# From the seventh quad of expert weights on, GpSimd subtracts the first of a quad's four low halves and VectorE the other three

## The chip, the cores and the metric

One core of one Trainium2 chip runs the whole computation in one launch. The metric is the device time of one execution in microseconds, and the time of a kernel is the median of its runs. Engines are named as the profile names them: PE (TensorE), DVE (VectorE), ACT (ScalarE), POOL (GpSimd) and SP (the queue that issues the weight transfers).

## The reference

512 latent tokens and 256 context tokens of width 1024 pass two transformer layers (windowed attention, gated linear attention), and the 512 latent tokens then pass a third block: attention and a state space model side by side, and a mixture of experts. Only the end of that last part is touched by the change:

```python
def hierarchical_moe(h, w_group_router, group_bias, w_expert_router, expert_bias, w_e_gate, w_e_up, w_e_down):
    ...
    a = jnp.einsum('td,edf->tef', ht, w_e_gate)
    u = jnp.einsum('td,edf->tef', ht, w_e_up)
    hid = jax.nn.silu(a) * u * gates[:, :, None]
    out = hid.reshape(t, N_EXPERTS * D_EXPERT) @ w_e_down.reshape(N_EXPERTS * D_EXPERT, d)
    return out.reshape(bsz, l, d)
```

There are 16 experts in 4 groups, and a token uses 2 experts of one group, so `gates` is zero elsewhere. All of it is float32.

## The kernel before, in words

A float32 product is made of three products of a faster kind: each operand is split into a high half (rounded, type float32r) and a low half (what the rounding left), and PE adds high times high, high times low and low times high (`three`, lines 638 to 640). Splitting a tile of weights takes two steps: ACT copies it rounded (the high), and DVE subtracts the high from the tile (the low).

The expert stage begins after 2355 us of 2659. Tokens are sorted by their expert group into 7 cells of 128 tokens, and each cell is multiplied with the weights of its group, 24 tiles of 128x1024 float32 (512 KB each) streamed from memory. Four tiles make a quad: a cell has four quads of gate and up weights (kinds 0 to 3, one expert each) and two of down weights (kinds 4 and 5). There are 42 quads. `QUADS` gives their order: a cell's kinds 0 and 1, then kinds 4 and 5 of the cell before, then its kinds 2 and 3. Quads are counted from 0 here, so the seventh is quad 6.

What happens to quad i:

- SP issues the transfer of its tiles j = 4i to 4i+3 into `MRAW`, a ring of 8 tile slots, and waits before each until the tile that lay in the slot has been read by the last of its readers (semaphore `expert_taken`, line 1059).
- ACT makes the four highs (`expert_high`, line 2330) into `MW0` or `MW1`, taken in turn by quad. It may write quad i only when PE has finished quad i-2, which used the same buffer.
- DVE makes the four lows (`expert_low`, line 3276) one by one, each when its high is done (semaphore `weight_high`, in the code `hi_done`).
- PE waits for all four lows and multiplies: 8 blocks of 128 features times the three products, 24 matmuls of 512 columns (`quad`), into one of four PSUM banks.
- ACT and DVE take the result out (`quad_left`): for kinds 0 to 3 a sigmoid (line 2354) and two DVE products (lines 3284 and 3289), for kinds 4 and 5 a high copy (line 2357) and a DVE subtraction (line 3296). Once a cell the hidden values are transposed by PE (`turn`) and split (lines 2364 and 3303). These DVE ops read one operand in PSUM.

The order of each engine is written out by hand: in step i of the loop over quads ACT and DVE first take out quad i-1, then make the highs and lows of quad i+1.

POOL has work at two places. Beside the state space model (from 1969 us to 2198 us) it makes small products and sums of matrices (lines 1093 to 1099). Early in the expert stage it makes seven selection matrices `SELT` of 128x512 (line 1108); these are needed only at the very end. Line 3071 is a DVE subtraction or sum in the state space part, from two tiles in SBUF, which runs beside POOL's small ops.

Of the kernel before, what the change touches and what calls it, by code (L numbers as in the profile page):

```python
# [15 lines left out]
F32 = mybir.dt.float32  # L16
FR = mybir.dt.float32r
I32 = mybir.dt.int32
ALU = mybir.AluOpType
# [22 lines left out]
ERING = 8  # L42
# [178 lines left out]
def backbone_kernel(nc, a, out_d):  # L221
# [5 lines left out]
    DENSE_SPLITS = sum(kinds[:NRING])  # L227


    QUADS = []  # L230
# [3 lines left out]
    with ctx:  # L234
        sem_cache = {}

        def sem(name):
            if name not in sem_cache:
                sem_cache[name] = ctx.enter_context(nc.semaphore(name))
            return sem_cache[name]  # L240

        def sb(stack, name, shape, dt=F32):
            return stack.enter_context(nc.sbuf_tensor(name, shape, dt))
# [32 lines left out]
        with ExitStack() as s11:  # L276
            MRAW = sb(s11, "MRAW", [P, ERING, TILE])
# [121 lines left out]
        def MW(i, low):  # L399

            return (MW0, MW1)[i % 2][:, low, :, :]
# [5 lines left out]
        def PV(i):  # L407

            return SSMP[:, i, :]
# [111 lines left out]
        def CM(i):  # L521
            return TQ[:, i // 2, LAT + P * (i % 2):LAT + P * (i % 2) + P]
# [23 lines left out]
        hi_done = sem("weight_high")  # L546
# [33 lines left out]
        ROUTE_LOGITS, ROUTE_GROUP, ROUTE_CELLS, ROUTE_EXPERT, ROUTE_GATES = ROUTE_STEPS  # L580
        TOKEN_GROUPS = 16
        GATHER_GROUPS = 32
        expert_landed = raw_full + [sem(f"expert_landed{i}") for i in range(RING, ERING)]


# [50 lines left out]
        def three(pe, out, ah, al, bh, bl, first, last):  # L636

            pe.matmul(out, al, bh, start=first, stop=False)  # L638
            pe.matmul(out, ah, bh, start=False, stop=False)  # L639
            return pe.matmul(out, ah, bl, start=False, stop=last)  # L640
# [169 lines left out]
        def norm_wait(e, nm, step, count):  # L810
            e.wait_ge(sem("norm_" + step), norm_count(nm, step, count))
# [216 lines left out]
        @block.sync  # L1028
        def _(sp):
            sp.dma_start(COND[:, :, :], a["cond"]).then_inc(sem("cond_landed"), 16)  # L1030
            sp.dma_start(VECS[:, :], a["vec"]).then_inc(loads, 16)
            sp.dma_start(CONST[:, :], a["const"]).then_inc(loads, 16)
            sp.dma_start(ROWS[:, :], a["row"]).then_inc(loads, 16)
            for i in range(RING):
                sp.dma_start(RAW[:, i, :], a["stream"][i]).then_inc(raw_full[i], 16)
            for k in range(KT):
                sp.dma_start(X[:, k, :], a["x"][:, k, :]).then_inc(sem(f"x_landed{k // 4}"), 16)
            rounds = NRING // RING
            with sp.Fori(1, rounds) as r:
                for i in range(RING):  # L1040
                    sp.wait_ge(raw_done[i], r)
                    sp.dma_start(RAW[:, i, :], a["stream"][bass.ds(r * RING + i, 1)].rearrange("o p n -> (o p) n")
                                 ).then_inc(raw_full[i], 16)
            for t in range(RING * rounds, NRING):
                sp.wait_ge(raw_done[t % RING], t // RING)
                sp.dma_start(RAW[:, t % RING, :], a["stream"][t]).then_inc(raw_full[t % RING], 16)


            sp.wait_ge(sem("route"), ROUTE_CELLS)
            group_of = [sp.value_load(GROUP_OF[0:1, c:c + 1], min_val=0, max_val=EXPERT_GROUPS - 1) for c in range(CELLS)]  # L1050
            for i in range(RING):
                sp.wait_ge(raw_done[i], RING_USES[i])
            for i, (c, kind) in enumerate(QUADS):
                for t in range(4):
                    j = 4 * i + t
                    if j == RING:
                        sp.wait_ge(mm_done, DENSE_GROUPS)
                    if j >= ERING:
                        sp.wait_ge(sem("expert_taken"), j - ERING + 1)
                    tile = a["stream"][bass.ds(group_of[c] * GROUP_TILES + (NRING + 4 * kind + t), 1)]  # L1060
                    sp.dma_start(MRAW[:, j % ERING, :], tile.rearrange("o p n -> (o p) n")).then_inc(expert_landed[j % ERING], 16)

            for k in range(KT):
                sp.wait_ge(sem("quad_read"), len(QUADS) + k + 1)
                sp.dma_start(out_d[:, k, :], X[:, k, 0:LAT]).then_inc(sem("stored"), 16)
            sp.wait_ge(sem("stored"), 16 * KT)


        @block.gpsimd
        def _(pool):  # L1070
            pool.memset(EPSV[:, :], EPS).then_inc(sem("eps_set"), 1)
            pool.memset(QUARTER[:, 0:1], TWO_PI / 4.0)
            pool.memset(QUARTER[:, 1:2], 1.5 * 2.0 ** 23).then_inc(sem("eps_set"), 1)
            pool.memset(VF[:, :, :, HD:2 * HD], 1.0).then_inc(sem("eps_set"), 1)

            norm_wait(pool, "post0", "x", 2 * KT)
            for k in range(KT):
                pool.memset(Y[:, k, :], 0.0).then_inc(sem("y_zero"), 1)

            norm_wait(pool, "post2", "x", 2 * KT)  # L1080
            for k in range(KT):
                pool.memset(Y[:, k, 0:LAT], 0.0).then_inc(sem("y_zero"), 1)


            pool.wait_ge(sem("ssm_prep"), SSM_PREP)

            def outputs_scaled(i):

                pool.wait_ge(sem(f"ssm_mats{i % 2}"), 16 * (i // 2 + 1))
                if i:  # L1090
                    pool.wait_ge(sem("ssm_out"), i)
                for c, f in ((0, 11), (1, 5)):
                    pool.tensor_scalar(TQ[:, 0:2, LAT + c * P:LAT + (c + 1) * P], MATS[:, i % 2, 2:4, :],
                                       PV(f)[:, i:i + 1], None, ALU.mult).then_inc(sem("c_steps"), 1)
                pool.wait_ge(sem("c_steps"), 2 * i + 2)
                pool.tensor_tensor(CM(0), CM(0), CM(3), ALU.add).then_inc(sem("ssm_c"), 1)
                pool.tensor_tensor(CM(2), CM(1), CM(2), ALU.subtract).then_inc(sem("ssm_c"), 1)
                pool.wait_ge(sem("ssm_c"), 3 * i + 1)
                pool.tensor_scalar(CM(3), CM(0), -1.0, None, ALU.mult).then_inc(sem("ssm_c"), 1)

            for i in range(16):
                outputs_scaled(i)


            pool.wait_ge(sem("route_exp"), 3)
            pool.wait_ge(sem("router_made"), 5)
            for c in range(CELLS):
                pool.tensor_scalar(SELT[:, c, :], DROW, SLOT[:, c:c + 1], None, ALU.is_equal).then_inc(sem("slots_picked"), 1)

        @block.tensor  # L1110
        def _(pe):
# [546 lines left out]

            def quad(i, c, kind):

                pe.wait_ge(sem("expert_taken"), 4 * i + 4)
                if i >= BANKS:
                    pe.wait_ge(sem("quad_read"), i - BANKS + 1)
                if kind >= 4:
                    pe.wait_ge(sem("turned_low"), 2 * c + 2)
                out = DP[:, i % BANKS, :].rearrange("p (a n) -> p a n", n=P)
                for k in range(KT):
                    xh, xl = (G[:, h, c, k, :] if kind < 4 else HT[:, h, k, :] for h in range(2))
                    wh, wl = (MW(i, h)[:, :, k * P:(k + 1) * P] for h in range(2))
                    last = three(pe, out, xh, xl, wh, wl, k == 0, k == KT - 1)  # L1670
                last.then_inc(sem("quad_made"), 1)
# [11 lines left out]
            for i, (c, kind) in enumerate(QUADS):  # L1683
                if kind == 4 and c == CELLS - 1:
                    turn(c)
                quad(i, c, kind)
                if kind == 0 and c:
                    turn(c - 1)
# [692 lines left out]
        def _(dve):  # L2381
# [217 lines left out]
            for it in range(MLP_STEPS):  # L2599
# [14 lines left out]
                for t in range(2 * KT):  # L2614
# [5 lines left out]
                    for c in range(2):  # L2620
                        i = 2 * t + c
# [500 lines left out]
            for t in range(2):  # L3122
                split_low(dve, nxt)
                for jj in range(2):
                    j = 2 * t + jj
# [146 lines left out]
            def expert_low(i, t):  # L3272

                j = 4 * i + t
                dve.wait_ge(hi_done, DENSE_SPLITS + j + 1)
                dve.tensor_tensor(MW(i, 1)[:, t, :], MRAW[:, j % ERING, :], MW(i, 0)[:, t, :].bitcast(F32), ALU.subtract  # L3276
                                  ).then_inc(sem("expert_taken"), 1)
# [27 lines left out]
            for t in range(4):  # L3305
                expert_low(0, t)
# [114 lines left out]
```

## Time and profile before

| | |
|---|---|
| median of 3 runs | 2665.66 us (2662.23 to 2670.85) |
| the profiled execution, its own time | 2661.2 us |
| its span in the trace | 2659.2 us |
| PE busy | 2456.0 us, 92% |
| DVE busy | 1689.5 us, 64% |
| ACT busy | 1088.2 us, 41% |
| POOL busy | 94.3 us, 4% |
| lows of expert tiles on DVE (line 3276) | 168, 196.4 us |
| highs of expert tiles on ACT (line 2330) | 168, 163.9 us |
| mean granted clock of PE over the span | 0.97 of full speed |

The profile is of one execution. Its shares are means over stages that differ: in the expert stage the transfers move about 340 GB/s, over the whole span 104 GB/s. Matmuls are pipelined, so a matmul's recorded duration is longer than the distance to the next one.

### The profile page before, as it was taken

What the parts mean: (1) busy time and instruction counts of PE and PEld (TensorE: products, weight loads), DVE (VectorE), ACT (ScalarE), POOL (GpSimd) and SP (SyncE); (2) the same over time, 40 slices, a digit from 0 to 9 for tenths busy, and PEclk for the clock granted to TensorE, in tenths of its full rate; (3) what the DMA queues carried; (4) which work ended last, traced back from release to release, by engine and by line L of the source; (5) the groups of instructions that cost most, each with busy time, mean ns of one, the idle gap of its engine ahead of it and who ended that gap; (6) DMA issues with size and microseconds to landing.
All of it is one profiled execution on the core that took longest, in us unless ns stands there. A gap on an engine that the chain in (4) does not pass through costs nothing. (4 is left out here: it accounts for less than half of the span.)

```text
span 2659.2 us, 32740 instructions
## 1 busy us (share of the span) xinstructions
PE 2456.0 (92%) x12252; PEld 2029.1 (76%) x12252; DVE 1689.5 (64%) x2738; ACT 1088.2 (41%) x1739; POOL 94.3 (4%) x111
## 2 busy tenths in 40 slices
PE   6969899899999998899998899998889999899998
PEld 5865558699999997687776788887766667677776
DVE  7667778775646466655553634446347997569994
ACT  4424443431212133423333422334446663377773
POOL 0000000000000000000000000000001330020000
PEclk8989999899999999999999999998999999999999
DMA  7220004133323332011111222222211222159993
GB/s 254 89 85 1 0 1 166 49 127 127 127 96 127 103 127 87 17 48 48 42 39 48 71 96 100 99 96 79 76 64 44 72 68 71 41 200 343 342 338 137
DMA packets 78131, 275.62 MB, mean 104 GB/s; under 512 B 8800, under 2 KB 9312, under 8 KB 77856
## 3 DMA queue, kind: packets, MB, share of 16 engines
q1 hardware_dynamic: 74016, 265.74, 28.6%
q10 hardware_dynamic: 3968, 7.88, 1.0%
q8 instruction: 97, 1.59, 0.3%
q14 instruction: 50, 0.41, 0.1%
HBM read 271.49 MB, written 2.10 MB: 103 GB/s over the span
## 5 line engine op out<-in xcount | busy, mean ns | idle before, releaser
L638 PE MATMUL DP<-HH,WL 128*128 128x384 f32 (+2 forms) x1408 | 517.7, 368 | 28.9 <-DVE WL L631 21.8
L640 PE MATMUL DP<-HL,WH 128*128 128x384 f32 (+2 forms) x1408 | 504.3, 358 | 0.0
L639 PE MATMUL DP<-HH,WH 128*128 128x384 f32 (+2 forms) x1408 | 504.3, 358 | 0.0
L631 DVE TENSOR_TENSOR WL<-RAW,WH 128x1024 fp32r<-128x1024 f32 x230 | 280.9, 1224 | 217.4 <-ACT WH L604 210.8
L638 PE MATMUL DP<-A,WL 128*128 128x384 f32 (+2 forms) x1072 | 382.0, 356 | 22.6 <-issue 8.3
L639 PE MATMUL DP<-A,WH 128*128 128x384 f32 (+2 forms) x1072 | 378.9, 353 | 0.0
L640 PE MATMUL DP<-A,WH 128*128 128x384 f32 (+2 forms) x1072 | 378.6, 353 | 0.0
L604 ACT ACTIVATE WH<-RAW 128x1024 fp32r<-128x1024 f32 x230 | 241.2, 1051 | 291.5 <-PE DP L640 211.8
L638 PEld LDWEIGHTS DP<-HH,WL 128*128 128x128 f32 x1408 | 267.5, 190 | 67.8 <-DVE WL L631 32.6
L639 PEld LDWEIGHTS DP<-HH,WH 128*128 128x128 f32 x1408 | 267.4, 190 | 29.4 <-issue 5.5
L640 PEld LDWEIGHTS DP<-HL,WH 128*128 128x128 f32 x1408 | 267.1, 190 | 25.5
L638 PEld LDWEIGHTS DP<-A,WL 128*128 128x128 f32 x1072 | 204.1, 190 | 43.1 <-issue 14.7
L768 DVE SCALAR_TENSOR_TENSOR MPROD<-RAW,COND 128x1024 f32<-128x1024 f32 x180 | 220.1, 1223 | 13.2 <-DMA RAW<-in_stream 6.1
L639 PEld LDWEIGHTS DP<-A,WH 128*128 128x128 f32 x1072 | 204.4, 191 | 16.5 <-issue 0.5
L640 PEld LDWEIGHTS DP<-A,WH 128*128 128x128 f32 x1072 | 204.0, 190 | 16.5
L3276 DVE TENSOR_TENSOR MW<-MRAW,MW 128x1024 fp32r<-128x1024 f32 x168 | 196.4, 1230 | 17.9 <-ACT MW L2330 17.7
L2330 ACT ACTIVATE MW<-MRAW 128x1024 fp32r<-128x1024 f32 x168 | 163.9, 1052 | 0.0
L638 PE MATMUL DP<-WH,HL 128*128 128x256 f32 x304 | 93.0, 306 | 18.3 <-issue 17.3
L2611 DVE TENSOR_TENSOR Y<-DP,Y 128x384 f32<-128x384 f32 (+2 forms) x64 | 35.2, 555 | 111.9 <-PE DP L640 111.9
L1898 ACT ACTIVATE SQ<-TQ 128x384 f32<-128x384 f32 (+2 forms) x64 | 33.6, 525 | 163.2 <-DVE TQ L2632 163.2
L638 PE MATMUL DP<-MW,G 128*128 128x512 f32 x224 | 89.7, 400 | 9.3 <-DVE MW L3276 9.2
L1827 ACT ACTIVATE PT<-XP 128x512 f32<-128x512 f32 x88 | 50.9, 593 | 98.8 <-PE XP L1205 54.6
(416 smaller groups left out, 3885.1 us busy)
## 6 DMA issues: line engine op xcount, KB each, us to landing
RAW<-in_stream SPq DMA_DIRECT2D x326, 512.0 KB, 3.3
MRAW<-in_stream SPq DMA_DIRECT2D x168, 512.0 KB, 5.4
MATS<-in_ssm ACTq DMA_DIRECT2D x16, 256.0 KB, 2.6
X<-in_x SPq DMA_DIRECT2D x8, 384.0 KB, 9.9
BW<-in_rel ACTq DMA_DIRECT2D x4, 512.0 KB, 3.4
out<-X SPq DMA_DIRECT2D x8, 256.0 KB, 2.0
COND<-in_cond SPq DMA_DIRECT2D x1, 1024.0 KB, 4.9
CONST<-in_const SPq DMA_DIRECT2D x1, 256.0 KB, 4.9
```

What stands on the lines that cost most here:

```text
L604: act.activation(WH[:, nxt.d % WRING, :], RAW[:, nxt.u % RING, :], ACT.Copy).then_inc(hi_done, 1)
L631: dve.tensor_tensor(WL[:, w, :], RAW[:, nxt.u % RING, :], WH[:, w, :].bitcast(F32), ALU.subtract).then_inc(raw_done[nxt.u % RING], 1)
L638: pe.matmul(out, al, bh, start=first, stop=False)
L639: pe.matmul(out, ah, bh, start=False, stop=False)
L640: return pe.matmul(out, ah, bl, start=False, stop=last)
L768: dve.scalar_tensor_tensor(MPROD[:, :], RAW[:, at.u % RING, :], 1.0, COND[:, s, :], ALU.mult, ALU.mult, accum_out=MODT[:, col, s:s + 1]).t ...
L1827: act.activation(PT[:, s % PT_RING, :], XP[:, s % 2, :], ACT.Exp).then_inc(sem("exponentials"), 1)
L1898: act.activation(SQ[:, i % 2, 0:b0 - a0], r, ACT.Square)
L2330: act.activation(MW(i, 0)[:, t, :], MRAW[:, j % ERING, :], ACT.Copy).then_inc(hi_done, 1)
L2611: dve.tensor_tensor(y, DP[:, bank(at), 0:b0 - a0], y, ALU.add).then_inc(bank_free[bank(at)], 1)
L3276: dve.tensor_tensor(MW(i, 1)[:, t, :], MRAW[:, j % ERING, :], MW(i, 0)[:, t, :].bitcast(F32), ALU.subtract).then_inc(sem("expert_taken"), 1)
```

## The change

From quad 6 on, the low of a quad's first tile (j = 4i) is subtracted by POOL, with a semaphore of its own, `expert_taken_beside`. DVE makes the lows of the other three. SP and PE wait on the semaphore that belongs to the tile. Quads 0 to 5 stay as they are, since POOL is then at its selection matrices. Arithmetic and data are the same.

```diff
@@ -580,6 +580,19 @@
+        BESIDE = 6
+
+        def beside(j):
+
+            return j % 4 == 0 and j // 4 >= BESIDE
+
+        def wait_taken(e, j):
+
+            if beside(j):
+                e.wait_ge(sem("expert_taken_beside"), j // 4 - BESIDE + 1)
+            else:
+                e.wait_ge(sem("expert_taken"), sum(not beside(i) for i in range(j + 1)))
+
@@ -1056,7 +1069,7 @@
                     if j >= ERING:
-                        sp.wait_ge(sem("expert_taken"), j - ERING + 1)
+                        wait_taken(sp, j - ERING)
@@ -1106,6 +1119,11 @@
+            for i in range(BESIDE, len(QUADS)):
+                pool.wait_ge(hi_done, DENSE_SPLITS + 4 * i + 1)
+                pool.tensor_tensor(MW(i, 1)[:, 0, :], MRAW[:, 4 * i % ERING, :], MW(i, 0)[:, 0, :].bitcast(F32), ALU.subtract
+                                   ).then_inc(sem("expert_taken_beside"), 1)
@@ -1658,7 +1676,8 @@
-                pe.wait_ge(sem("expert_taken"), 4 * i + 4)
+                wait_taken(pe, 4 * i)
+                wait_taken(pe, 4 * i + 3)
@@ -3272,6 +3291,8 @@
                 j = 4 * i + t
+                if beside(j):
+                    return
```

In DVE's order, from the split of cell 0's hidden values (`HT`) on, that is quads 6 and 7 with what is taken out between them. Before:

```order
L3303 TENSOR_TENSOR HT<-XP,HT 128x512 [waits turned_high] x2
L3276 TENSOR_TENSOR MW0<-MRAW,MW0 128x1024 [waits weight_high] x4
L3284 SCALAR_TENSOR_TENSOR TQ<-DP,GSLOT,TQ 128x256 [waits expert_sigmoid]
L3289 TENSOR_TENSOR TQ<-DP,TQ 128x256 [waits expert_weighed]
L3276 TENSOR_TENSOR MW1<-MRAW,MW1 128x1024 [waits weight_high] x4
```

And now (line 3276 has become 3297, the others move by 21 too):

```order
L3324 TENSOR_TENSOR HT<-XP,HT 128x512 [waits turned_high] x2
L3297 TENSOR_TENSOR MW0<-MRAW,MW0 128x1024 [waits weight_high] x3
L3305 SCALAR_TENSOR_TENSOR TQ<-DP,GSLOT,TQ 128x256 [waits expert_sigmoid]
L3310 TENSOR_TENSOR TQ<-DP,TQ 128x256 [waits expert_weighed]
L3297 TENSOR_TENSOR MW1<-MRAW,MW1 128x1024 [waits weight_high] x3
```

One subtraction of four is gone from each quad; nothing else on DVE has moved. POOL's order at its end, where the selections were the last of its work, is now:

```order
L1112 TENSOR_SCALAR TQ<-TQ 128x128 [waits ssm_c]
L1121 TENSOR_SCALAR SELT<-TR,SLOT 128x512 [waits router_made,route_exp]
L1121 TENSOR_SCALAR SELT<-TR,SLOT 128x512 x6
L1125 TENSOR_TENSOR MW0<-MRAW,MW0 128x1024 [waits weight_high]
L1125 TENSOR_TENSOR MW1<-MRAW,MW1 128x1024 [waits weight_high]
L1125 TENSOR_TENSOR MW0<-MRAW,MW0 128x1024 [waits weight_high]
```

Behind the selections stand 36 subtractions (three are shown), one a quad, each behind the first high of its quad.

## Rows read from the trace of the kernel before

**Rows 1.** One line of the kernel, the lows on DVE
```profile
L3276 DVE TENSOR_TENSOR MW<-MRAW,MW x168: 1210/1219/1643, 2356.6 to 2621.1; 128x1024 fp32r<-128x1024 f32 x168
```
**Rows 2.** Busy time in windows: five cells of six quads, and two of them
```profile
core 0: us, PE busy (x) PEld busy (x) DVE busy (x) ACT busy (x) POOL busy (x), PEclk, DMA share, GB/s
2399.64:2584.22 184.58, 172.73 (x762) 138.03 (x761) 167.88 (x182) 132.80 (x161) 0.00 (x0) 1.00 0.94 343
2399.64:2436.49 36.85, 34.49 (x154) 27.56 (x153) 33.57 (x38) 26.55 (x33) 0.00 (x0) 1.00 0.95 344
...
2510.35:2547.29 36.94, 34.57 (x154) 27.63 (x153) 33.58 (x38) 26.57 (x33) 0.00 (x0) 1.00 0.93 344
```
**Rows 3.** Waits in these five cells: total us, times, longest us
```profile
ACT TQ L2354 <- PE DP L640: 33.8, 20, 2.3
...
PE DP L638 <- DVE MW L3276: 11.9, 15, 0.9
DVE TQ L3284 <- ACT TQ L2354: 8.1, 10, 0.9
...
DVE MW L3276 <- ACT MW L2330: 2.3, 10, 0.3
```
**Rows 4.** The chain that ended last: start us, us, what
```profile
2496.95 0.24 PE DP L640
...
2497.50 1.07 ACT MW L2330
...
2498.59 4.64 DVE MW L3276 x4
...
2503.28 0.50 PE DP L638
...
2508.79 0.24 PE DP L640
```
**Rows 5.** Timeline of ACT and DVE: start us, us, instruction, [idle before]
```profile
2485.63 3.90 ACT L2330 ACTIVATE MW<-MRAW 128x1024 fp32r<-128x1024 f32 x4
...
2486.72 4.63 DVE L3276 TENSOR_TENSOR MW<-MRAW,MW 128x1024 fp32r<-128x1024 f32 x4 [0.26 <-ACT MW L2330]
...
2498.59 3.50 DVE L3276 TENSOR_TENSOR MW<-MRAW,MW 128x1024 fp32r<-128x1024 f32 x3
```
**Rows 6.** Timeline of DVE and POOL in the state space part; last line 3071
```profile
2031.75 1.29 DVE L3071 TENSOR_TENSOR TQ<-PR 128x512 f32<-128x512 f32 x2
...
2042.32 0.94 DVE L3071 TENSOR_TENSOR TQ<-PR 128x512 f32<-128x512 f32 x1
...
2041.23 0.93 POOL L1093 TENSOR_SCALAR TQ<-MATS,SSMP 128x256 f32<-128x256 f32 x1
2042.25 0.46 POOL L1096 TENSOR_TENSOR TQ<-TQ 128x128 f32<-128x128 f32 x1
2042.67 0.91 POOL L1097 TENSOR_TENSOR TQ<-TQ 128x128 f32<-128x128 f32 x1
...
L3071 DVE TENSOR_TENSOR TQ<-PR x32: 684/941/948, 2031.8 to 2195.7; 128x512 f32<-128x512 f32 x32
```
**Rows 7.** Timeline of POOL's selections, of DVE and ACT beside them
```profile
2368.84 1.58 POOL L1108 TENSOR_SCALAR SELT<-TR,SLOT 128x512 fp32r<-128x512 f32 x1 [170.50 <-PE XP L1653]
2370.39 2.70 POOL L1108 TENSOR_SCALAR SELT<-TR,SLOT 128x512 fp32r<-128x512 f32 x1
2385.30 2.71 POOL L1108 TENSOR_SCALAR SELT<-TR,SLOT 128x512 fp32r<-128x512 f32 x1
...
2368.96 1.64 DVE L3276 TENSOR_TENSOR MW<-MRAW,MW 128x1024 fp32r<-128x1024 f32 x1
...
2399.76 1.06 ACT L2330 ACTIVATE MW<-MRAW 128x1024 fp32r<-128x1024 f32 x1
```
**Rows 8.** Transfers of expert tiles, from issue to landing
```profile
DMA to landing us min/median/max: 3.1/5.4/9.0
```
**Rows 9.** Busy time in a later window, columns as in rows 2
```profile
2600.00:2625.00 25.00, 21.01 (x94) 16.63 (x94) 20.35 (x22) 14.74 (x19) 0.00 (x0) 1.00 0.48 176
```

## What the change is predicted to do

> **What bounds the kernel now.** I went from the coarse to the fine. The page first: the span is 2659.2 us and the profiled execution took 2661.2 us, 2.0 us of which lie outside the span. The changed line makes the low half of an expert tile, which happens 168 times, all of them in the last eighth of the run [rows 1]. The change touches the last 36 of its 42 quads. Next the windows over that stage: it repeats in cells of six quads, and five full cells take 36.85 to 36.94 us each [rows 2]. In a cell PE is busy 34.5 us, DVE 33.6, ACT 26.6, GpSimd 0, and the DMA engines stand at 94%. Three resources look full, so shares don't decide; waits do. In those five cells no row of the view names a DMA as what was waited for: PE's one wait is for the DVE lows (11.9 us at 15 places), ACT waits for PE, DVE for ACT [rows 3]. The chain of waits then shows the loop. A quad's matmuls run from 2503.28 to 2509.03 (5.75 us). The quad two later uses the same weight buffer, so ACT may make its first high only when these are done, and DVE's lows follow it. Read at the turn before: PE ends at 2497.19, ACT starts the first high at 2497.50 (1.07 us, to 2498.57), DVE makes four lows from 2498.59 (4.64 us), PE starts at 2503.28, 0.04 us later [rows 4]. That loop spans two quads, so it is passed 3 times a cell, and 36.93 / 3 = 12.3 us a turn. The four lows are 4.66 us of it (2498.57, the end of the first high, to 2503.23).
>
> **The change, part by part.** For quads 6 to 41 one low of four leaves DVE for GpSimd; the ops queued behind are unchanged. The loop through the even quads passes the lows of quads 6, 8, ... 40, which is 18 turns (the two interleaved loops run side by side, so it is 18 and not 36).
>
> Removed on DVE: one low per quad. Four lows take 4.64 us and three take 3.50 [rows 4, 5], so 1.14 us a quad. But DVE cannot simply start earlier. Its first low is now tile 1, whose high ends 0.95 us after that of tile 0 (four highs take 3.90 us and one 1.06: 2.84 / 3) [rows 5, 7]. Without anything else the three lows would be ready at 0.97 + 3.50 = 4.47 us after the first high, against 4.66 now: 0.19 us gained a turn, 18 x 0.19 = 3.4 us. That is all that the change can give, since ACT's highs set the start.
>
> Added on GpSimd: one two-input subtraction of 128x1024 a quad. Its start lies 0.09 us after what it waits for, going by the first small subtraction (2041.23 + 0.93 to 2042.25) [rows 6]. The trace has no such op of 1024 elements, only of 128: 0.46 us alone, and 0.42 from start to start (2042.25 to 2042.67) [rows 6]. Upper end for its length: 8 x 0.42 = 3.4 us; lower end: two operands at the rate of the one-operand row below, 1.7 us. Either way it is done before DVE's third low, so its own length would be hidden.
>
> What isn't hidden is what it does to DVE. DVE's subtraction L3071 reads two tiles in SBUF, as the lows do. Before GpSimd joins in, two of them take 1.29 us together, and the shortest of all 32 took 0.684; beside a GpSimd op of 128 elements and two operands one takes 0.94, and 0.941 is the median of the 32 [rows 6]. So DVE stood still for 0.26 us while GpSimd read 2 x 128 elements. The second place is the lows themselves: with GpSimd's selection op (512 elements, one operand) started 0.12 us ahead, a low took 1.64 us instead of 1.22 [rows 1, 7], a loss of 0.42 us, though the GpSimd op lasted 1.58. The loss goes with what GpSimd reads: 0.42 / 512 = 0.82 ns per element for one operand, 0.26 / 128 = 2.0 ns for a pair. For 1024 pairs I take 8 x 0.26 = 2.1 us, from the row of the same kind of op. Low end: 2 x 1024 x 0.82 ns = 1.7 us. High end of this reading: the DVE op started 0.07 us after the GpSimd op, so the reading may last 0.33 us, and 8 x 0.33 = 2.6.
>
> The Trainium skill (SBUF — State Buffer, "Who interferes with whom") says that a DVE instruction with two SBUF inputs contends with a GpSimd instruction that reads SBUF, and that whoever starts first blocks the other fully; the trace agrees that DVE stops, by the 0.94 us against 0.68. It also says that the pair is held for the whole instruction, and there the trace differs: 0.42 us lost beside an op of 1.58. The Trainium skill (GPSIMD Engine Reference, "Elementwise — side-by-side cycle accounting") gives 4497 ns for a two-input op of 2048 elements; half of it, 2.25 us, is an estimate of the hold by that page, which would make the sum below 21 us instead of 18.
>
> Who is first? In every even quad of the loop DVE has finished the lows of the quad before when ACT ends the first high (in the row it waits 0.26 us for it) [rows 5], and it can ask again only 0.95 us later. So GpSimd is always first. Per turn: 0.08 us start, 2.1 us hold, three lows 3.50 = 5.68 us after the first high, against 4.66: **+1.02 us**. In the turn with DVE's HT ops (they read one operand in PSUM) the first low comes 0.1 us after the first high as well, so it is the same. 18 x 1.02 = **18.4 us**. The odd quads are delayed alike and have their slack beside the even ones.
>
> At no cost: SP now waits for the GpSimd low before it refills tile 0's slot. That low is done about 2.4 us after the first high ends, 3.5 after it starts, instead of 2.3. A tile lands 5.4 us after issue in the median, 9.0 at most [rows 8], and is wanted when the slot comes round two quads later: 3.5 + 9.0 = 12.5 us at worst, against a turn that has grown to 13.3, so 0.8 us to spare. The next refills wait behind it on SP, but DVE's lows free their slots later still. PE's extra wait ends before the old one. GpSimd has nothing else here; its seven selections end at 2388.0, before quad 6's first high at 2399.76 [rows 7].
>
> Sum: 2661.2 + 18.4 = 2679.6 us for the profiled execution. That execution lies 4.5 us under the median of the runs shown, 2665.66; on the median it is **2684 us**, 0.7% slower. Anything within 0.3% (8 us) is no difference that a measurement of this kernel tells.
>
> **Rivals.**
> - *GpSimd holds DVE for its whole op, or loses its turn first.* For it: GpSimd's later selections took 2.70 us where the first took 1.58 [rows 7], so it does queue behind a low and then blocks the next. If the hold is 3.4 us, a turn costs 0.08 + 3.4 + 3.50 - 4.66 = 2.3 us and the whole 42 us: 2708. (The Trainium skill's rule above, held for the whole instruction, is this rival.) A low of the quad before still in flight would add 1.14 to a turn of 1.02, 39 us in all. Against: the 0.42 us of loss beside 1.58, and the gap of 0.95 us in which DVE asks for nothing.
> - *DVE isn't held up.* Place: the first low after each first high; it decides if a long low and a long GpSimd op share the port without loss. Then -3.4 us: 2662. For it only DVE's 91% in the cells (relief should help); against it [rows 6, 7], the loss at two places and with two kinds of GpSimd op.
> - *The hold is shorter than 1.7 us*, because long ops read ahead better than 128 elements show. Below a hold of 1.08 us (4.66 - 3.50 - 0.08) there is no loss at all; 1.4 us costs 0.32 a turn, 6 us: 2671.
>
> One thing I looked at and left out: PE would be busy 34.5 us of 40.0, 86%. Its granted clock stays at 1.00, the upper level of 2.4 GHz, in a stretch with 84% of busy time (21.01 of 25) [rows 9], so I add nothing for a slower clock.
>
> **Chances and range.** Forecast (hold 1.7 to 2.6 us) 0.66; whole-op hold or lost turn 0.14; no hold-up 0.12; hold under 1.7 us 0.08. The hold of 1.7 us gives 0.62 x 18 = 11 us, 2677; 2.6 us gives 1.52 x 18 = 27 us, 2693. The range takes those, half of the short-hold case below and part of the long one above, and the scatter of the runs: 2669 to 2703. Slower by over 0.3%: 0.66 + 0.14 + half of the 0.08, less a point for scatter: 0.83. Same: no hold-up and the other half, 0.14. Faster by over 0.3% needs 8 us and the most that there is to gain is 3.4: 0.03.
>
> **What would show it.** In the profile after: cells of six quads at about 40.0 us instead of 36.93; GpSimd's new op starting 0.1 us after each first high; the first of DVE's three lows about 2.4 us long (1.22 + 2.18 - 0.97), the other two 1.22; PE's wait for the lows up by about 1 us a turn; DVE's busy time a cell near 34 us although a quarter of its lows are gone (6.8 us taken off, 6 x 1.21 of standing still put on); quads 0 to 5 unchanged. The mechanism is wrong if the first low stays at 1.22 us, the size if it is far from 2.4. A wait of ACT for a landing would show that the refill isn't free.

## The result, and the profile after

| | before | after |
|---|---|---|
| median, runs side by side | 2664.64 us (2662.23 to 2670.85) | 2691.9 us (2691.32 to 2693.1) |
| ratio | | 1.0101 (95% interval 1.0088 to 1.0114) |
| span of the profiled execution | 2659.2 us | 2690.5 us |

The kernel is 1.0% slower, 27 us by the medians. The forecast was 2684 us with a range of 2669 to 2703. The profiled executions differ by 31.3 us, but 3.8 of these lie ahead of the expert stage: its first high starts at 2355.49 in the one and at 2359.28 in the other. Quad 6's first high follows 44.3 us later in both. All that the change does comes behind it.

The new op, from the views of one line. Between the slashes stand the shortest, the median and the longest duration in ns:

```profile
L1125 POOL TENSOR_TENSOR MW<-MRAW,MW x36: 2389/2419/2862, 2404.8 to 2647.5; 128x1024 fp32r<-128x1024 f32 x36
...
L3297 DVE TENSOR_TENSOR MW<-MRAW,MW x132: 1209/1213/2775, 2360.4 to 2652.0; 128x1024 fp32r<-128x1024 f32 x132
```

The median of DVE's lows has hardly moved, 1.21 us against 1.22 in [rows 1], but the longest takes 2.78 us against 1.64. The timeline says which are long. ACT, GpSimd and DVE in one even quad:

```profile
2500.96 1.05 ACT L2349 ACTIVATE MW<-MRAW 128x1024 fp32r<-128x1024 f32 x1
...
2502.09 2.41 POOL L1125 TENSOR_TENSOR MW<-MRAW,MW 128x1024 fp32r<-128x1024 f32 x1 [5.21 <-ACT MW L2349]
...
2502.99 2.59 DVE L3297 TENSOR_TENSOR MW<-MRAW,MW 128x1024 fp32r<-128x1024 f32 x1 [1.20 <-ACT MW L2349]
2502.99 4.86 DVE L3297 TENSOR_TENSOR MW<-MRAW,MW 128x1024 fp32r<-128x1024 f32 x3 [1.20 <-ACT MW L2349]
```

GpSimd starts 0.08 us after the first high, DVE's first low 0.90 us after GpSimd, and it takes 2.59 us instead of 1.22. Its own 1.22 us taken off the end, DVE was held until 2504.36, 2.27 us after GpSimd's start. Three lows took 3.50 us in [rows 5] and take 4.86 here. The lows are ready 0.98 + 4.86 = 5.84 us after the first high, against 4.66 in [rows 4]: 1.18 us a turn.

The busy time by cell answers to [rows 2]:

```profile
core 0: us, PE busy (x) PEld busy (x) DVE busy (x) ACT busy (x) POOL busy (x), PEclk, DMA share, GB/s
2447.26:2487.70 40.44, 34.70 (x154) 27.48 (x153) 34.94 (x31) 26.56 (x34) 14.94 (x6) 1.00 0.88 309
2403.61:2447.26 43.65, 37.56 (x154) 29.96 (x153) 35.08 (x31) 26.54 (x33) 15.27 (x6) 0.92 0.83 294
2568.60:2610.62 42.02, 36.12 (x154) 28.75 (x153) 35.08 (x31) 26.55 (x33) 15.08 (x6) 0.96 0.86 302
```

The first row is the usual cell: 40.44 us instead of 36.93, 3 x 1.17 more. DVE is busy 34.9 us, more than the 33.6 before, with a quarter of its lows gone: time in which it stands still counts as busy. The other two rows show what was not expected. Their PE clock is 0.92 and 0.96. It fell to its lower level of 1.2 GHz for 3.4 us twice in the one cell and once in the other, and once more at 2647.3, behind the five full cells; before, it was 1.00 through all of this stage. Each fall costs 1.6 us (42.02 - 40.44, or half of 43.65 - 40.44).

The sum: 18 turns x 1.17 = 21.1 us, four falls x 1.6 = 6.4, together 27.5, against 31.3 - 3.8 = 27.5 in the two profiles and 27.3 in the medians. The fourth fall lies in no full cell, and its price is taken from the other three.

What the waits call this has changed. In [rows 3] PE waited for the DVE lows. Now PE waits on two semaphores, and the view puts it down to "issue", as does the chain, in which DVE's lows have nearly vanished:

```profile
PE DP L651 <- issue: 17.2, 9, 2.1
...
DVE MW L3297 <- ACT MW L2349: 9.6, 12, 1.2
```
```profile
2505.83 0.23 PE DP L653
2506.06 1.90 issue
2507.95 0.47 PE DP L651
```

The first is for three cells (2447.26 to 2568.60), the second is a piece of the chain. 2507.95 is 0.10 us after the end of DVE's third low (2502.99 + 4.86), so the 1.90 us are still a wait for DVE, though no name says so.

### The profile page after: what moved, and what is told of

Its sections match the earlier page's. It is cut to its first block and busy times, and to the rows that moved or that the text cites. A ratio compares the mean times of both kernels' runs of the same rounds, so it can differ in the third digit from the quotient of the medians.

```text
span 2690.5 us, 32758 instructions
## 1 busy us (share of the span) xinstructions
PE 2466.2 (92%) x12252; PEld 2037.2 (76%) x12252; DVE 1697.9 (63%) x2702; ACT 1088.3 (40%) x1739; POOL 186.4 (7%) x147
## 5 line engine op out<-in xcount | busy, mean ns | idle before, releaser
L3297 DVE TENSOR_TENSOR MW<-MRAW,MW 128x1024 fp32r<-128x1024 f32 x132 | 205.0, 1604 | 34.9 <-ACT MW L2349 34.9
L1125 POOL TENSOR_TENSOR MW<-MRAW,MW 128x1024 fp32r<-128x1024 f32 x36 | 90.1, 2503 | 167.9 <-ACT MW L2349 167.9
L1917 ACT ACTIVATE SQ<-TQ 128x384 f32<-128x384 f32 (+2 forms) x64 | 33.6, 525 | 165.3 <-DVE TQ L2651 165.3
```

The costliest lines, as they stand in the source:

```text
L1125: pool.tensor_tensor(MW(i, 1)[:, 0, :], MRAW[:, 4 * i % ERING, :], MW(i, 0)[:, 0, :].bitcast(F32), ALU.subtract).then_inc(sem("expert_take ...
L1917: act.activation(SQ[:, i % 2, 0:b0 - a0], r, ACT.Square)
```

## Experiments

The theory: a DVE low reads two operands in SBUF, and it stands still while GpSimd reads. The rivals: the loss is in the handing over (SP's later refill, PE's second semaphore), or GpSimd holds DVE for a whole op. Times are medians; each ratio is to runs of the kernel before on the same chip (medians 2665 to 2667 us), with its 95% interval. A cell is the time between the first highs of quads six apart.

**GpSimd writes, but reads nothing.**

```diff
-                pool.tensor_tensor(MW(i, 1)[:, 0, :], MRAW[:, 4 * i % ERING, :], MW(i, 0)[:, 0, :].bitcast(F32), ALU.subtract
-                                   ).then_inc(sem("expert_taken_beside"), 1)
...
+                pool.memset(SPARE[:, :], 0.0).then_inc(sem("expert_taken_beside"), 1)
```

> The kernel after, with GpSimd's 36 subtractions replaced by 36 memsets of 128x1024 into a spare tile: GpSimd writes as much, reads nothing, and signals the same semaphore. DVE still makes three lows of four, SP and PE wait as in the kernel after; the low half of each quad's first tile is left out. Theory (DVE stands still while GpSimd reads): the first of DVE's three lows is back at 1.22 us (2.59 in the kernel after), three lows take 3.50 instead of 4.86, a cell of six quads takes 36.4 to 36.9 us instead of 40.4, time 2658 to 2666 us, ratio to before 0.998 to 1.000. Rival A (the loss is in the handing over: SP's later refill, PE's second semaphore): nothing given back, a cell 40 us, 2690. Rival B (any GpSimd op on SBUF holds DVE for its length, reads or not): first low 1.22 us plus what of a memset of about 1 us lies beyond 0.95 us, cells near 37, and DVE rows beside it longer than 1.22.

Measured: 2657.66 us, ratio 0.9978 (0.9964 to 0.9993). Four cells in the view by windows, then one quad's GpSimd op and three lows in the timeline:

```profile
2434.96:2580.32 145.36, 137.64 (x610) 110.33 (x609) 108.40 (x121) 106.25 (x130) 22.89 (x24) 1.00 0.95 347
```
```profile
2459.63 0.95 POOL L1128 MEMSET SPARE<- 128x1024 f32 x1 [5.28 <-ACT MW L2351]
...
2460.55 3.50 DVE L3299 TENSOR_TENSOR MW<-MRAW,MW 128x1024 fp32r<-128x1024 f32 x3 [0.95 <-ACT MW L2351]
```

145.36 / 4 = 36.34 us a cell, 0.59 or 3 x 0.19 less than before: the gain that the prediction worked out for a DVE that isn't held up. Three lows are back at 3.50 us. All semaphores, the later refill and the split are still there, so the handing over costs nothing. Rival B is hardly tested, since the memset runs beside the first low for only 0.03 us (2459.63 + 0.95 against 2460.55): that a write by GpSimd doesn't hold DVE is not shown by this run. The cells and the median lie just under what was expected. The median is 7.6 us below the kernel before; the cells give 3.5 of it, and the rest is not accounted for.

**Half of the columns.**

```diff
-                pool.tensor_tensor(MW(i, 1)[:, 0, :], MRAW[:, 4 * i % ERING, :], MW(i, 0)[:, 0, :].bitcast(F32), ALU.subtract
+                pool.tensor_tensor(MW(i, 1)[:, 0, 0:TILE // 2], MRAW[:, 4 * i % ERING, 0:TILE // 2], MW(i, 0)[:, 0, 0:TILE // 2].bitcast(F32), ALU.subtract
```

> The kernel after, with GpSimd subtracting only 512 of the 1024 columns of the tile; the other half of that low is left out. Theory: the hold goes with the elements read. After: 2.28 us for 1024 pairs (GpSimd starts 0.90 us before DVE's first low, which takes 2.59 instead of 1.22), so 1.14 us for 512, of which 0.24 lies behind the start of DVE's first low: that takes 1.45 us, three lows take 3.73, the turn of two quads costs 0.98 + 3.73 - 4.66 = 0.05 us more than before, so 1 us in all: 2662 to 2670. A fixed part in the hold shows as a first low above 1.45. Rival (the loss is in the handing over): a cell stays at 40.4 us and the time at 2690. Rival (a fixed hold per op): first low stays at 2.6.

Measured: 2666.67 us, ratio 1.0007 (0.9995 to 1.002), cells 148.34 / 4 = 37.09 us.

```profile
2466.96 1.30 POOL L1125 TENSOR_TENSOR MW<-MRAW,MW 128x512 fp32r<-128x512 f32 x1 [5.17 <-ACT MW L2349]
...
2467.86 1.48 DVE L3297 TENSOR_TENSOR MW<-MRAW,MW 128x1024 fp32r<-128x1024 f32 x1 [0.95 <-ACT MW L2349]
```

The hold is 0.90 + 1.48 - 1.22 = 1.16 us for 512 pairs and 2.27 for 1024: 2.17 ns a pair and a fixed part of about 0.05 us. Here 0.9 us of it fall in the gap before DVE's first low, and only the rest costs.

**Both operands the same tile.**

```diff
-... MW(i, 0)[:, 0, :].bitcast(F32), ALU.subtract
+... MRAW[:, 4 * i % ERING, :], ALU.subtract
```

> The kernel after, but GpSimd subtracts the raw tile from itself, so both operands are the same 1024 columns; the low half of the tile is left out (it is zero). It tells two readings of why GpSimd's added subtraction in extra_two held DVE for 1.70 us (2 x 1024 x 0.83 ns) while in the kernel after it holds 2.27 us. Reading A (operands): reading the same place twice is faster; the hold is 1.70 us, DVE's first low 2.0 us instead of 2.59, a cell 38.7 us. Reading B (who is first): an op that had to queue for the port has its start-up behind it, and an op that finds it free is paced by its own loop; the hold stays 2.27 us, the first low 2.6, a cell 40.4 us.

Measured: 2678.02 us (one run), cells 38.87 us, DVE's first low 2.07 us.

```profile
L1125 POOL TENSOR_TENSOR MW<-MRAW x36: 1892/1894/1897, 2404.6 to 2633.2; 128x1024 fp32r<-128x1024 f32 x36
```

With a single run it is the cells that count, and they repeat to 0.02 us. Reading A holds: the hold is 0.90 + 2.07 - 1.22 = 1.75 us, and GpSimd's op is shorter by as much, 1.89 instead of 2.42. The change's op reads two places and pays for it. Why, no run shows. In all three subtractions the hold ends about 0.15 us before GpSimd's op does: 2.27 of 2.42 us, 1.16 of 1.30, 1.75 of 1.89.

**The hold by itself: a subtraction that nobody waits for**, with all four lows on DVE.

```diff
...
+            pool.memset(SPARE[:, :], 1.0).then_inc(sem("extra"), 1)
+            for i in range(6, len(QUADS)):
+                pool.wait_ge(sem("extra"), i - 5)
+                pool.wait_ge(hi_done, DENSE_SPLITS + 4 * i + 1)
+                pool.tensor_tensor(SPARE[:, :], SPARE[:, :], SPARE[:, :], ALU.subtract).then_inc(sem("extra"), 1)
```

> The kernel before, all four lows on DVE and all its waits, with one GpSimd subtraction of 128x1024 added for each quad from 6 on. It reads and writes a spare tile, and nobody waits for it. It starts when the first high of the quad is done, as in the kernel after. Theory: DVE has just begun its first low (0.02 to 0.04 us after the high, GpSimd 0.09), so GpSimd waits one or two lows and then stops DVE for 2.3 us; a low of 3.5 us shows in each quad, each turn of two quads is 2.3 us longer, 18 x 2.3 = 41 us: 2700 to 2710, ratio 1.013 to 1.017. Rival (handing over): nothing was handed over, so 2665, cells of 36.9 us.

Measured: 2710.1 us, ratio 1.0165 (1.0138 to 1.0193). The total is at the upper end of what was expected, but its parts are others. The timeline of one quad and two cells in the view by windows:

```profile
2477.45 2.87 POOL L1115 TENSOR_TENSOR SPARE<-SPARE 128x1024 f32<-128x1024 f32 x1 [6.90 <-ACT MW L2337]
...
2478.48 2.92 DVE L3283 TENSOR_TENSOR MW<-MRAW,MW 128x1024 fp32r<-128x1024 f32 x1
```
```profile
2445.98:2490.95 44.97, 37.48 (x154) 29.75 (x153) 41.29 (x37) 26.53 (x33) 16.45 (x6) 0.92 0.82 280
2490.95:2534.50 43.55, 36.41 (x153) 28.67 (x152) 41.31 (x37) 26.54 (x33) 15.80 (x6) 0.96 0.84 292
```

The long low is 2.92 us, so the hold is 1.70 us and not 2.3 (its two operands are one place). The rest of the total is PE's clock. It fell ten times in this stage, nine times for 3.4 us and once for 6.8: twice in the first of these cells, once in the second. One fall more costs 44.97 - 43.55 = 1.42 us. Without its own fall the second cell would take 42.1 us, which is 1.74 us a turn more than before: one hold a turn, and not one for each of its two quads. 18 x 1.70 = 30.6 us of holds and about 15 us of falls make the 45 us that the medians show. The low that was under way finished undisturbed, and the next one waited. GpSimd's op waited too: it took 2.87 us, and 1.89 where it was shortest. GpSimd and DVE take turns.

**The same with one operand** (`pool.tensor_scalar(SPARE[:, :], SPARE[:, :], 1.0, None, ALU.mult)`).

> As the one before, but GpSimd's extra op has one operand: it multiplies the spare tile of 128x1024 by 1.0. Theory: the hold is the reading of one operand, 1024 x 0.82 ns = 0.85 us, although the op itself lasts about 3 us; one low a quad takes 2.06 us instead of 1.22, 18 x 0.85 = 15 us: 2675 to 2684, ratio 1.004 to 1.007. Rival (held for the whole instruction): about 3 us a turn, 54 us: 2719. Rival (handing over): 2665.

Measured: 2680.81 us, ratio 1.0058 (1.004 to 1.0077), cells 157.61 / 4 = 39.40 us, 0.82 a turn. One of GpSimd's ops in the timeline, and the views of its line and of DVE's:

```profile
2470.00 3.74 POOL L1115 TENSOR_SCALAR SPARE<-SPARE 128x1024 f32<-128x1024 f32 x1 [4.46 <-ACT MW L2337]
```
```profile
L1115 POOL TENSOR_SCALAR SPARE<-SPARE x36: 2774/3584/3741, 2405.0 to 2636.7; 128x1024 f32<-128x1024 f32 x36
L3283 DVE TENSOR_TENSOR MW<-MRAW,MW x168: 1209/1216/2062, 2360.7 to 2640.8; 128x1024 fp32r<-128x1024 f32 x168
```

The longest low is 2.06 us: the op held DVE for 0.84. Of its 3.74 us it waited about 1 for the low under way, since the shortest of the 36 took 2.77; even against that the hold is less than a third. So a hold isn't the length of the op in general. Here it goes with what GpSimd reads, 0.82 ns per element of one operand. The ops with holds of 0.84, 1.75 and 2.27 us all write 1024 elements, so the size of the write doesn't set the hold.

**Only the even quads.**

```diff
-            return j % 4 == 0 and j // 4 >= BESIDE
+            return j % 8 == 0 and j // 4 >= BESIDE
...
-            for i in range(BESIDE, len(QUADS)):
+            for i in range(BESIDE, len(QUADS), 2):
```

> The kernel after, but only the even quads (6, 8, ... 40) hand their first low to GpSimd, 18 instead of 36; the odd quads' four lows are all on DVE. Theory: the time is set by a loop of two quads (a quad's matmuls, the first high of the quad two later, its lows, its matmuls), the loss in it is 1.18 us a turn, and the loop through the even quads alone has all of it, so leaving the odd quads alone gives nothing back: cells of 40.0 to 40.5 us, 2685 to 2692 us, ratio 1.007 to 1.010. Rival (the loss is a sum over ops, of DVE's or the port's time): half of it comes back, cells of 38.7 us, about 2678, ratio 1.005.

Measured: 2693.4 us, ratio 1.0098 (1.008 to 1.0116), the same as the whole change and just above the 2692 expected at most; PE's clock fell four times here too.

```profile
2447.40:2487.84 40.44, 34.35 (x154) 27.62 (x153) 34.16 (x34) 26.58 (x33) 7.23 (x3) 1.00 0.82 293
```

A cell without a fall takes 40.44 us, as with all of GpSimd's ops. The loss goes by loops of two quads, 18 of them, and not by ops.

**PE's idle time filled.**

```diff
...
+                if i >= BESIDE and i % 2 == 0:
+                    for _ in range(6):
+                        pe.matmul(DP[:, i % BANKS, :], SELT[:, 0, 0:P], SELT[:, 1, :], start=True, stop=True)
                 wait_taken(pe, 4 * i)
...
```

The added matmuls write a PSUM bank, so the wait for that bank now comes ahead of them.

> The kernel after, with six matmuls of 512 columns added ahead of each even quad from 6 on, 6 x 0.227 = 1.4 us, where PE waits about 2.1 us for the lows. They write the quad's own PSUM bank, which the quad's first matmul then overwrites. Theory: in the kernel after PE's granted clock fell to half for 3.4 us at four places in this stage (none in the kernel before), because PE idles more, and each cost about 1.6 us (a cell of 42.0 instead of 40.4); with the idle time filled the clock stays up, all cells take 40.4 us, and 6 us come back: 2683 to 2688, ratio to before 1.007 to 1.009. Rival (the clock falls for another reason): the falls stay, 2692, or more where the added matmuls delay the quad. Rival (the falls are of no account): they go and the time stays 2692.

Measured: 2687.93 us (2683.95 to 2695.48), ratio 1.0078 (1.0052 to 1.0104). The first cell, and the four after it:

```profile
2403.70:2444.22 40.52, 38.96 (x172) 30.85 (x171) 35.04 (x31) 26.59 (x33) 14.90 (x6) 1.00 0.88 315
2444.22:2606.32 162.10, 155.95 (x682) 123.39 (x681) 140.11 (x121) 106.30 (x129) 59.49 (x24) 1.00 0.89 310
```

In the profile the falls in the five cells are gone, and all take 40.5 us; one stays behind the last cell. With three falls fewer at 1.6 us, 4.8 us should come back. The five cells give 4.4 (202.62 us against 207.01, from 2403.61 to 2610.62) and the medians 4.0, but the intervals of the two ratios overlap. So the price of a fall rests on the cells.

**PE takes the highs first**, all lows on DVE as before.

```diff
-                pe.wait_ge(sem("expert_taken"), 4 * i + 4)
+                pe.wait_ge(hi_done, DENSE_SPLITS + 4 * i + 4)
...
+                for k in range(KT):
+                    pe.matmul(out, parts[k][1], MW(i, 0)[:, :, k * P:(k + 1) * P], start=(k == 0), stop=False)
+                    pe.matmul(out, parts[k][0], MW(i, 0)[:, :, k * P:(k + 1) * P], start=False, stop=False)
+                pe.wait_ge(sem("expert_taken"), 4 * i + 4)
                 for k in range(KT):
-                    last = three(pe, out, xh, xl, wh, wl, k == 0, k == KT - 1)
+                    last = pe.matmul(out, parts[k][0], MW(i, 1)[:, :, k * P:(k + 1) * P], start=False, stop=(k == KT - 1))
```

> The kernel before (all lows on DVE), with PE's 24 matmuls of a quad in another order: first the 16 that need only the highs, as soon as the four highs are done, then the 8 that need the lows. If the loop of two quads sets the time, it loses what the lows took behind the highs, 5.72 - 3.90 = 1.8 us a turn, and something else becomes the bound: PE itself at 6 x 5.45 + 1 = 33.7 us a cell, DVE at about 34, or the transfers, 12.6 MB a cell, at the 353 GB/s that is the highest rate in the trace 35.6 us. With the transfers as the bound a cell takes 35.6 to 36.3 us instead of 36.93 and the gain is 4 to 9 us: 2656 to 2661, ratio 0.997. Rival (transfers can go faster than that, DVE or PE binds): cells of 34 us, gain about 20 us: 2645. Rival (the loop isn't what binds): no change.

Measured: 2646.38 us, ratio 0.9917 (0.9895 to 0.9939): 20 us faster than before, and the best kernel of this study. Five cells:

```profile
2402.32:2569.99 167.67, 167.67 (x762) 139.27 (x761) 165.81 (x182) 132.97 (x162) 0.00 (x0) 1.00 0.99 378
```

33.53 us a cell, PE busy all the time and DVE 99% of it. The loop was what bound the stage. I had expected the transfers to bind at 353 GB/s, with 2656 to 2661 us; they moved 378, and the rival with 2645 us is what came.

**Both together**: highs first, and the first low on GpSimd.

> The kernel after (first low of a quad on GpSimd from quad 6 on) with PE's matmuls in the new order, highs first. With all lows on DVE that order took 33.53 us a cell, PE busy 100% and DVE 99% of it. Theory: the hold is no saving for DVE even where DVE is the full engine. Per quad it takes off one low (1.14 us) and puts on 1.37 us of standing still, and DVE's first low must wait for the second high: at least 0.23 us more a quad, 1.4 us a cell, up to 1.2 us a quad, 7 us a cell. Cells of 35 to 40 us, 2655 to 2685: slower than highs_first (2646) by 0.3% or more. Rival (with the loop gone the hold falls beside waiting, and handing a low over relieves DVE): cells of 33.5 us or less, 2646 or less.

Measured: 2653.72 us, ratio 0.9955 (0.9939 to 0.9972), cells of 35.3 us, 7 us slower than with all lows on DVE.

```profile
2431.80:2573.00 141.20, 135.27 (x610) 111.12 (x609) 140.65 (x121) 106.94 (x129) 67.36 (x24) 1.00 0.97 356
```

DVE is busy 99.6% of the time and PE stands idle for 1.5 us a cell again. A cell is 1.8 us longer, near the lower of the two bounds expected, and the time 2653.72 is just under the 2655 expected. Even where DVE is the full engine, taking a quarter of its lows away slows it.

## Why the prediction was right

*The bound.* The loop of two quads, with the lows on it, was right. The highs-first order took the loop away and the cell fell to 33.5 us; the even quads alone cost as much as all.

*The removed low* was worth 0.19 us a turn and not 1.14, since the second high is then the start. The write-only kernel measured just that.

*The hold* was the right mechanism with a size 8% short: 2.1 us taken, 2.27 measured, so 1.17 us a turn instead of 1.02, and 21.1 us instead of 18.4. The prediction's second estimate, 2.25 us and 21 us in all, was nearer. I scaled the loss beside an op of 128 pairs by 8. DVE's op had started 0.07 us after GpSimd's there, and this piece of the hold was left out of the value and kept only as the high end (2.6). The half-size kernel shows how to scale: 0.05 us and 2.17 ns a pair from the start of the GpSimd op. For 128 pairs that is 0.33 us, just what [rows 6] holds; times 8 it gives 2.6 because the fixed part is then counted eight times.

*The clock* is the step that failed. "I add nothing" rested on one window with 84% of busy time at a clock of 1.00 [rows 9]. The usual cell after is as busy (34.70 of 40.44) with a clock of 1.00 too, and yet the clock fell four times for 6.4 us in all. A mean over a window didn't tell: in this trace two of the falls (2411.8 and 2425.4) came at or just behind a wait of 2.1 us, in cells where PE had waited 0.9 us at most before [rows 3]. But five other waits of 2.1 us, which ended at 2454.27 and 2494.71 for two, had no fall behind them, so what decides stays open. The loss was 27.3 us instead of 18.4; of what was missing the hold is 2.7 and the clock 6.4. That the measured time still lies inside the range is in part luck: the range reached that far for a hold of 2.6 us, and the clock used up that room.

*What was costed at nothing* held. SP's later refill never made ACT wait for a landing, though the longest landing was 9.7 us; PE's second wait and the semaphores cost nothing (write-only kernel); quads 0 to 5 took the same 44.3 us.

*The rivals.* The hold for a whole op was priced at 3.4 us and fell with 2.27. For a subtraction it was wrong in the length of the op, which is 2.42 us, more than in kind, since the hold is the op but for 0.15 us. As a rule it fell with the one-operand kernel: 2.77 us of work at the least, 0.84 of hold. "DVE isn't held up" fell with the first low of 2.59 us. The Trainium skill (SBUF — State Buffer, "Who interferes with whom") was borne out in that a GpSimd op that reads stops a DVE op with two SBUF inputs. That one which only writes doesn't is not tested here, with 0.03 us of overlap. That the port is held for the whole instruction is nearly so for the subtraction (2.27 of 2.42 us) and not so for the op with one operand (0.84 of 2.77).

## What to carry to other kernels

Before a DVE op with two SBUF operands is given to GpSimd, count what GpSimd reads and where DVE stands meanwhile: DVE loses that time unless it has nothing of that kind to do, and here one op moved took off 1.14 us and put on 1.37. If a few ops sit in a loop between two engines, look for what the other engine can do before they are done; putting the 16 matmuls that need no lows first gave 20 us, where sharing the lows lost 27. And busy time is no measure of relief: DVE's rose from 33.6 to 34.9 us a cell when a quarter of its lows was taken away.

## What the runs showed of the hardware

- Beside DVE's 128x1024 subtractions GpSimd's op held DVE for 2.27 us with two different operands of 1024 elements, 1.16 us with 512, 1.70 to 1.75 us when both operands were one place, and 0.84 us with one operand. A memset that ended 0.03 us after the first low began left the low at its old length.
- For a subtraction the hold ended about 0.15 us before the op (2.27 of 2.42 us, 1.16 of 1.30, 1.75 of 1.89). A multiplication with one operand of 1024 elements lasted 2.77 us at the least and held DVE for 0.84.
- A DVE low under way wasn't interrupted: GpSimd's subtraction then took 2.87 us instead of 1.89, and the next low 2.92 instead of 1.22.
- PE's clock fell from 2.4 to 1.2 GHz, mostly for 3.4 us at a time, four times in the kernel after (waits of PE up to 2.5 us) and ten times with the added subtraction (up to 3.2 us); each fall cost 1.4 to 1.6 us. In the cells of the kernels with one operand and with the same tile twice, where PE waited 1.75 us at most, it did not fall; but behind the cells of the kernel with the highs first it fell for 6.8 us beside waits of 1.7.
- Transfers of 512 KB tiles moved 378 GB/s over 168 us in the kernel with the highs first, against 343 in the kernel before.
